# A hybrid attention layer on eight cores: earlier row squares and norm transposes, and a third block of K on the first half of x

## What was changed

- The first third-block columns (128 of them) come with the first weights, so that on each half of the first 128 rows of x the program multiplies three blocks of K and not two; `k_second(0, 2)` goes. The load `third_early` goes, its columns travel in `first_w` and `first_b`. The warm-up is 9 matmuls and not 7 ahead of the first load.
- Rows 4 to 7 of x are loaded between the other loads, and all row squares, the root and the reciprocal come before the index query is copied. `norm_rows(0)` and `norm_rows(1)` stand three to four blocks of K sooner.
- ScalarE rounds the index keys (VectorE did). ScalarE's order of roundings and relus changes, and of the logits 3, 4 and 5, 6 are issued in pairs.
- At the end the product with the post gains stays in PSUM, and the last 256 columns are scaled by ScalarE and added to the residual by GpSimd.
- All inputs lie in one DRAM tensor, in the order of their loads. Some semaphores are merged. Tasks of ScalarE in the search start up to two steps sooner.

```diff
-WARM_UP = 7, 1
+WARM_UP = 9, 1
...
-ACT_TASKS = {3: ["H7"], 5: ["H8"], 6: ["H9"], 8: ["H10"], 10: ["P"], 11: ["H11"], 13: ["L0"], 14: ["L1"], 16: ["Q"], 17: ["V0"], 19: ["V1"], 20: ["V2"], 22: ["V3"],
+ACT_TASKS = {1: ["H7"], 3: ["H8"], 5: ["H9"], 7: ["H10"], 9: ["P"], 10: ["H11"], 13: ["L0"], 14: ["L1"], 16: ["Q"], 17: ["V0"], 19: ["V1"], 20: ["V2"], 22: ["V3"],
...
-                sp.dma_start(first_a[:, W_A], t_in["first_w"]).then_inc(S["first_w_loaded"], 16)
+                sp.dma_start(first_w0[:], t_in["first_w"]).then_inc(S["first_w_loaded"], 16)
                 sp.dma_start(first_b[:, X_B], t_in["x_first"]).then_inc(first_loaded[1], 16)
-                sp.dma_start(unit_raw(2)[:, EARLY], t_in["third_early"]).then_inc(early_loaded, 16)
...
                 sp.dma_start(iqraw[:, IQ_HALVES[0]], t_in["w_iq"]).then_inc(iq_w_loaded[0], 16)
+                load_rows(4)
                 sp.dma_start(iqraw[:, IQ_HALVES[1].start:], t_in["w_iq_tables"]).then_inc(iq_w_loaded[1], 16)
-                sp.dma_start(unit_raw(2)[:, THIRD_REST], t_in["third_rest"]).then_inc(unit_loaded[2], 16)
                 for a, table in enumerate((rotC, rotS)):
                     sp.dma_start(table[0:ROT, :], t_in["rot"][a][0:ROT, :]).then_inc(S["ki_tables_loaded"], 16)
+                load_rows(5)
+                sp.dma_start(unit_raw(2)[:, THIRD_REST], t_in["third_rest"]).then_inc(unit_loaded[2], 16)
+                load_rows(6)
+                load_rows(7)
                 sp.dma_start(unit_raw(3)[:, THIRD], t_in["third"]).then_inc(unit_loaded[3], 16)
-                for t in range(4, TILES):
-                    load_rows(t)
...
+            for a in range(2):
+                raw, hi, lo = third_w(a)
+                pool.wait_ge(S["early_hi"], a + 1)
+                g.tensor_tensor(lo, raw, hi.bitcast(F32), ALU.subtract).then_inc(S["early_lo"], 1)
...
+            pool.wait_ge(S["residual_loaded"], 32)
+            pool.wait_ge(S["last_scaled"], 1)
+            g.tensor_tensor(oS[:, LAST_COLS], oS[:, LAST_COLS], xr[:, LAST_COLS], ALU.add).then_inc(S["last_ready"], 1)
...
-                for cb in range(2):
+                for cb in range(3):
+                    if cb == 2:
+                        pe.wait_ge(S["early_hi"], 1)
                     mm(k_bank(cb, n), w_hi[cb], xh[:, 0, cols], start=True, stop=False)
...
-            k_second(0, 2)
...
             k_second(2, 2)
+            pe.wait_ge(S["ident_ready"], 2)
+            norm_rows(0)
             k_second(3, 2)
...
             i.then_inc(S["qiT_psum"], 1)
+            norm_rows(1)
             k_second(4, 2)
             k_second(5, 2)
-            k_second(6, 2, (0,))
-            norm_rows(0)
-            k_second(6, 2, (1,))
-            norm_rows(1)
+            k_second(6, 2)
...
-            logits(3)
...
             k_second(0, 3, (0,))
+            logits(3)
             logits(4)
+            k_second(0, 3, (1,))
             logits(5)
-            k_second(0, 3, (1,))
             logits(6)
...
+            def norm_out(n):
+                act.wait_ge(S["rbc_psum"], n + 1)
+                A(rbc[:, half[n]], pb[7], ACT.Copy).then_inc(S["rbc_ready"], 1)
+
+            def round_key(n):
+                act.wait_ge(S["ki_rope"], 3 + n)
+                A(kiH[0:HD, half[n]], kk[0:HD, half[n]], ACT.Copy).then_inc(S["ki_hi"], 1)
...
             round_iq(0)
+            square_rows(4)
+            round_iq(1)
...
-            round_iq(1)
-            for n, cols in ((2, THIRD_REST), (3, THIRD)):
...
-            square_rows(4)
             square_rows(5)
+            round_second(2, THIRD_REST)
+            square_rows(6)
+            square_rows(7)
...
+            round_second(3, THIRD)
             act.wait_ge(S["iq_psum"], 1)
...
+            round_fourth(2)
+            norm_out(0)
+            round_fourth(3)
             act.wait_ge(S["qiT_psum"], 1)
             A(qiH[:].rearrange("p h s -> p (h s)"), pb[2], ACT.Copy).then_inc(S["qi_hi"], 1)
...
+            norm_out(1)
             for n in range(2):
...
+                round_key(n)
+            round_unit(4)
+            relu(0)
+            round_unit(5)
+            relu(1)
+            relu(2)
+            act.wait_ge(S["r_psum"], 1)
+            A(rb[:], pb[7][:, 0:OWN], ACT.Copy).then_inc(S["r_ready"], 1)
+            relu(3)
...
+            A(oS[:, LAST_COLS], out_psum(2), ACT.Copy, scale=rstdo[:]).then_inc(S["last_scaled"], 1)
             act.wait_ge(S["out_ready"], 2)
+            act.wait_ge(S["last_ready"], 1)
...
-            for n in range(2):
-                cols = slice(n * HALF, (n + 1) * HALF)
-                V.scalar_tensor_tensor(oS[:, cols], oS[:, cols], rstdo[:], xr[:, cols], ALU.mult, ALU.add).then_inc(S["out_ready"], 1)
+            for part, (_, cols) in enumerate(OUT_PARTS[0:2]):
+                V.scalar_tensor_tensor(oS[:, cols], out_psum(part), rstdo[:], xr[:, cols], ALU.mult, ALU.add).then_inc(S["out_ready"], 1)
...
+    memory = nc.dram_tensor("inputs", (sum(sizes),), F32, kind="ExternalInput").ap()
```

More of the change, by code:

```diff
@@ L86 @@
 HALVES = 3
-EARLY = slice(0, 2 * P)
 FIRST_X = slice(0, 2 * P)
@@ L96, in parts @@
     return [slice(a, b) for a, b in zip(at, at[1:])]
-GAIN_A, X_A, KI_A, W_A = parts(KB, HALF, HD, FIRST)
-X_B, KI_B, W_B = parts(HALF, 3 * HD, FIRST)
+GAIN_A, X_A, KI_A = parts(KB, HALF, HD)
+X_B, KI_B, W_B = parts(HALF, 3 * HD, FIRST + P)
 IQ_HALVES = parts(KB // 2 * IQC, KB // 2 * IQC)
 IQ_TABLES = parts(KB * IQC, KB, RH, RH)[1:]
+LOAD_ORDER = ("first_a", "first_w", "x_first", "first_b", "x_second", "first_rest", "xT", "w_ki", "x_rows", "w_iq", "w_iq_tables", "third_rest", "third",
+              "fourth", "rot", "admit", "own_T", "taps", "units", "post_gains")
 KI_PARTS = (slice(0, 1), slice(1, 4), slice(4, 8))
@@ L145 @@
 OUT_PARTS = ((0, slice(0, HALF)), (1, slice(HALF, HALF + 2 * P)), (5, slice(HALF + 2 * P, DM)))
+LAST_COLS = OUT_PARTS[-1][1]
 LOGITS = [(h, n) for h in range(IH) for n in range(2)]
@@ L201, in build @@
         junk_high, _, _ = place("junk_high", [P, SEQ], BF16, o_kd)
-        first_a, _, e = place("first_a", [P, W_A.stop], F32, o_key)
+        first_a, _, e = place("first_a", [P, KI_A.stop], F32, o_key)
         first_b, _, e = place("first_b", [P, W_B.stop], F32, e)
@@ L205, in build @@
         gain = first_a[:, GAIN_A]
+        first_w0, _, _ = place("first_w0", [P, FIRST + P], F32, o_rbc)
         kt, _, _ = place("kt", [P, SEQ], I32, o_kd)
@@ L280, in build @@
         pb = [banks[:, b, :] for b in range(8)]
-        names = """ki_tables_loaded tables_loaded xg_loaded xo_loaded adm_loaded adm2_loaded taps_loaded xr_loaded gP_loaded
+        names = """ki_tables_loaded tables_loaded conv_loaded xo_loaded adm_loaded adm2_loaded residual_loaded
             wi_first ramp first_w_loaded ki_swapped stored consts_ready ident_ready x_hi x_lo wi_hi wi_lo iqw_hi iqw_lo
@@ L329, in first_w, with third_w @@
         def first_w(a):
-            raw = (first_a[:, W_A], first_b[:, W_B])[a]
+            raw = (first_w0[:], first_b[:, W_B])[a][:, 0:FIRST]
             return raw, whi[:, 0, a * FIRST:(a + 1) * FIRST], wlo[:, 0, a * FIRST:(a + 1) * FIRST]
+        def third_w(a):
+            raw = (first_w0[:], first_b[:, W_B])[a][:, FIRST:FIRST + P]
+            return raw, unit_hi(2)[:, a * P:(a + 1) * P], unit_lo(2)[:, a * P:(a + 1) * P]
         def iq_raw(a):
@@ L483, in _ @@
                     sp.dma_start(unit_raw(n)[:, FOURTH], t_in["fourth"][n - 2]).then_inc(second_loaded[n], 16)
+                load_unit(4)
                 sp.wait_ge(S["iq_psum"], 1)
                 sp.dma_start(adm[:], t_in["admit"]).then_inc(S["adm_loaded"], 16)
-                load_unit(4)
                 load_unit(5)
@@ L507, in _ @@
                     sp.dma_start(table[ROT:P, :], t_in["rot"][a][ROT:P, :]).then_inc(S["tables_loaded"], 16)
-                sp.dma_start(xg[:], t_in["own_T"]).then_inc(S["xg_loaded"], 16)
-                sp.dma_start(taps[:], t_in["taps"]).then_inc(S["taps_loaded"], 16)
+                sp.dma_start(taps[:], t_in["taps"]).then_inc(S["conv_loaded"], 16)
+                sp.dma_start(xg[:], t_in["own_T"]).then_inc(S["conv_loaded"], 16)
                 gather_k(0)
@@ L530, in _ @@
                         sp.wait_ge(S["own_psum"], 6)
-                        sp.dma_start(xr[:], t_in["x_rows"][SEQ - P:SEQ, :]).then_inc(S["xr_loaded"], 16)
+                        sp.dma_start(xr[:], t_in["x_rows"][SEQ - P:SEQ, :]).then_inc(S["residual_loaded"], 16)
                     if kind == "gP":
-                        sp.dma_start(gP[:], t_in["post_gains"].to_broadcast((P, DM))).then_inc(S["gP_loaded"], 16)
+                        sp.dma_start(gP[:], t_in["post_gains"].to_broadcast((P, DM))).then_inc(S["residual_loaded"], 16)
                 sp.wait_ge(S["out_ready"], 1)
@@ L581, in _, with split_fourth @@
```

(133 more changed lines are left out.)

10 lines of the change are left out of this document (3 added, 7 removed).

## The program it belongs to

```python
def reference(x, norm_pre_g, w_in, conv_w, w_out, norm_post_g):
    xn = rms_norm(x, norm_pre_g[l])
    proj = jnp.einsum("bsd,dp->bsp", xn, w_in[l])
    (h, b_gate, c_gate, z_conv, q, k, v, z_attn, q_idx, k_idx, w_idx) = jnp.split(proj, split_idx, axis=-1)
    y_conv = short_conv_mixer(h, b_gate, c_gate, conv_w[l]) * jax.nn.silu(z_conv)
    q, k = rope on the first 16 of 64 dims of every head; q_idx, k_idx likewise
    # per query: score = sum over 4 index heads of w_idx * relu(q_idx . k_idx * IDX_DIM ** -0.5)
    # among admissible keys, keep the 256 best, then softmax attention on them
    o = sparse_indexed_attention(q, k, v, q_idx, k_idx, w_idx, pos, top_k)
    y_attn = o * jax.nn.silu(z_attn)
    y = jnp.einsum("bsm,md->bsd", jnp.concatenate([y_conv, y_attn], axis=-1), w_out[l])
    return x + rms_norm(y, norm_post_g[l])
```

## The kernel as it stood

| | before |
|---|---|
| time, median of 3 | 188.9 us (188.85 to 188.95) |
| time of the profiled execution | 188.74 us |
| its span, slowest core | 186.9 us |
| spans of all cores | 185.9 to 186.9 us |
| TensorE (PE) busy | 178.8 us, 96% |
| VectorE (DVE) busy | 127.3 us, 68% |
| ScalarE (ACT) busy | 127.8 us, 68% |
| GpSimd (POOL) busy | 115.9 us, 62% |
| TensorE on the chain that ended last | 90% of the span |

### Its profile

One profiled execution on the slowest core, in us unless ns is written; L12 is line 12 of the kernel. 1 busy time (PEld: TensorE's weight loads), 2 busy tenths in 40 slices (PEclk: granted clock), 3 DMA queues, 4 the chain that ended last, 5 costly groups with the idle time before them and its releaser, 6 DMA issues.

```text
span 186.9 us, 2864 instructions; the slowest of 8 cores (185.9 to 186.9 us)
## 1 busy us (share of the span) xinstructions
PE 178.8 (96%) x970; PEld 151.3 (81%) x970; DVE 127.3 (68%) x321; ACT 127.8 (68%) x227; POOL 115.9 (62%) x72
## 2 busy tenths in 40 slices
PE   7799999999989999999999999999999999999980
PEld 7588888898768888888888888999878878889960
DVE  1455832369878988778898978915367888696453
ACT  4377775475587678876687787249638889998460
POOL 2222200070792968899949999539993787899900
PEclk9999999999999999999999999999999999999999
DMA  5999999958992555648657069995546564691003
GB/s 126 261 335 328 341 348 295 363 166 211 305 250 70 162 174 153 166 73 274 184 89 250 1 170 297 328 309 193 159 146 235 196 204 168 232 334 75 0 4 112
DMA packets 13871, 37.79 MB, mean 202 GB/s; under 512 B 1808, under 2 KB 4496, under 8 KB 13856
## 3 DMA queue, kind: packets, MB, share of 16 engines
q1 hardware_dynamic: 13712, 37.34, 64.5%
q10 hardware_dynamic: 144, 0.26, 0.4%
HBM read 34.39 MB, written 0.52 MB: 187 GB/s over the span
## 4 chain that ended last, share of the span: by engine, by line
PE 90%; DMA 3%; ACT 2%; DVE 1%; issue 1%; SPq 0%; DVEq 0%; ACTq 0%
PE banks L642 20%; PE banks L644 20%; PE banks L643 20%; PE banks L775 8%; PE banks L947 4%; PE banks L932 4%; PE banks L921 3%; DMA first_b<-x_first 3%; PE banks L730 1%; PE banks L729 1%; PE banks L719 1%; PE banks L715 1%; PE banks L713 1%; PE banks L796 1%; PE banks L797 1%; ACT banks L1065 1%
## 5 line engine op out<-in xcount | busy, mean ns | idle before, releaser
L553 POOL TENSOR_TENSOR wlo<-wraw,whi 128x1024 fp32r<-128x1024 f32 x18 | 43.0, 2401 | 18.2 <-ACT whi L986 18.2
L642 PE MATMUL banks<-whi,xh 128*128 128x512 f32 x72 | 28.1, 391 | 0.0
L644 PE MATMUL banks<-whi,xl 128*128 128x512 f32 x72 | 28.0, 390 | 0.0
L643 PE MATMUL banks<-wlo,xh 128*128 128x512 f32 x72 | 28.0, 389 | 0.0
L986 ACT ACTIVATE whi<-wraw 128x1024 fp32r<-128x1024 f32 x20 | 20.8, 1052 | 6.5 <-DMA wraw<-units 6.5
L553 POOL TENSOR_TENSOR more_lo<-more_raw,more_hi 128x1024 fp32r<-128x1024 f32 x9 | 21.4, 2394 | 5.2 <-ACT more_hi L986 5.2
L642 PE MATMUL banks<-xh,whi 128*128 128x512 f32 x52 | 20.5, 395 | 0.0
L643 PE MATMUL banks<-xl,whi 128*128 128x512 f32 x52 | 20.3, 390 | 0.0
L644 PE MATMUL banks<-xh,wlo 128*128 128x512 f32 x52 | 20.3, 390 | 0.0
L1107 ACT ACTIVATE junk_low<-key,cand 128x512 bf16<-128x512 f32 (+1 forms) x16 | 13.3, 829 | 6.7 <-DVE cand L1351 4.9
L1107 ACT ACTIVATE junk_high<-key,cand 128x512 bf16<-128x512 int16 (+1 forms) x16 | 12.3, 770 | 5.6 <-DVE cand L1351 4.2
(11 more groups left out here) (237 smaller groups left out, 469.3 us busy)
## 6 DMA issues: line engine op xcount, KB each, us to landing
wraw<-units SPq DMA_DIRECT2D x24, 512.0 KB, 5.1
more_raw<-units SPq DMA_DIRECT2D x9, 512.0 KB, 5.3
rows<-x_rows SPq DMA_DIRECT2D x8, 512.0 KB, 16.2
xraw<-xT SPq DMA_DIRECT2D x6, 512.0 KB, 11.1
whi_raw<-units SPq DMA_DIRECT2D x4, 512.0 KB, 6.7
adm<-admit SPq DMA_DIRECT2D x2, 512.0 KB, 5.1
iqraw<-w_iq_tables SPq DMA_DIRECT2D x1, 532.0 KB, 19.5
iqraw<-w_iq SPq DMA_DIRECT2D x1, 520.0 KB, 17.5
```

Of the source, the lines that this page charges most:

```text
L553: g.tensor_tensor(unit_lo(n), unit_raw(n), unit_hi(n).bitcast(F32), ALU.subtract).then_inc(S["w_lo"], 1)
L642: mm(acc, lh, rh, start=first, stop=False)
L643: mm(acc, lh, rl_, start=False, stop=False)
L644: return mm(acc, ll, rh, start=False, stop=last)
```

## On the chip

The edit cost 1.2% of the run time.

| | before | after |
|---|---|---|
| median of 6 runs each | 188.96 us | 191.52 us |
| lowest and highest | 188.85, 190.09 us | 190.45, 193.41 us |
| slowest core of the profiled run | 186.9 us (core 7) | 190.0 us (core 2) |
| fastest core of the profiled run | 185.9 us | 186.3 us |
| ScalarE (ACT) busy, slowest core | 127.8 us | 130.1 us |

The ratio of the times is 1.0116, with a 95% interval of 1.0089 to 1.0144: the changed kernel is slower by about 2.2 us. The ratios leave out two slow executions, the highest of these six and one of 213.01 us in a later experiment. The cores lay within 1.0 us of each other before and lie within 3.7 us now.

What follows compares the result with a forecast made beforehand. TensorE was taken to bound the kernel, with 178.8 us of matmuls staying; gains of 0.5 (start), 0.6 (middle) and 0.1 us (tail) sum to 1.2 us, less about 0.1 for new waits: 187.8 us, range 187.2 to 188.5.

Steps and rivals of the forecast that it cites:

- 0.5 us at the start: Start: eleven matmuls, not eight, ahead of the wait for x's second half; next step near 10.8, not 11.36: 0.5 us gained.
- The wait of 1.0 us: Start: TensorE's wait for the second half of x's first rows, one of two waits the change could win back.
- At the end: Tail: ScalarE's copy of 256 columns and GpSimd's sum stand beside 1.1 us of VectorE: 0.1 us gained.
- The norm sooner: Middle: the norm's root done near 40, not 44.3; TensorE comes to the first transposes near 41.9.
- The 0.6 us wait at a logit: Middle: TensorE's wait for a logit bank VectorE frees late goes, as first logits are added about a microsecond sooner: 0.6 us.
- ends sooner, where nothing waits for it: Middle: the search ends sooner after the earlier logits, but nothing waits for its end; no gain or cost counted.
- about 0.1 for small new waits: Whole kernel: about 0.1 us taken off the 1.2 us sum of gains for small new waits.
- The rival named ahead: First norm transposes: late last rows of x hold TensorE 2 us, index query copied late: 189.6 us; slower given 0.07.

## Review

### Why the prediction was wrong

The prediction was 187.8 us, faster by 1.1 us; the kernel became slower by about 2.2 us (ratio 1.0116).

- **The start and the end.** The prediction had 0.5 us at the start, from three blocks of K ahead of the wait for x's second half. Measured, the second row block of x begins at 10.8 us on the mean of the cores and not at 11.1 us: 0.3 us. The wait of 1.0 us that the term was taken from was that of one core; on the others it was none to 0.7 us. At the end it had 0.1 us; from the last reciprocal to the end of the span it is 4.1 us on the mean of the cores and was 4.4 us: 0.3 us. Both terms had the right sign and together came to the 0.6 us predicted, which is in part luck, as one was too large and the other too small.
- **The norm sooner.** Its root was to be done near 40 us with no wait for TensorE. It starts at 40.8 to 43.0 us, by cores (43.4 to 44.1 us before). On the slowest core the load of the last rows of x landed only at 41.7 us, and TensorE waited 0.4 us for the norm. The 0.6 us wait at a logit was to go with it; it went on the slowest core, while two other cores kept one of 0.6 and 0.9 us.
- **The step that failed.** The prediction said that the search for the threshold "ends sooner, where nothing waits for it", and so gave no price to ScalarE's tasks in it, though the change moved them ahead by one or two steps. VectorE rests 4.57 us behind the mask in the kernel before, which looks like slack. But TensorE's second convolution input waits for V blocks that VectorE finishes only after the mask. In the kernel before that left the search 0.8 us on the slowest core, and 0.3 to 1.1 us by cores.
- **The main cause of the loss.** ScalarE does half of the search's counting and, between the counts, rounds weight units (blocks of 512 KB). Moved ahead, it waits inside the search for units 7 and 10, which are loaded only when TensorE has freed their places: 1.42 and 2.70 us on the slowest core, where units 7 to 10 had no wait before. The search grew from 57 us (56.7 to 57.5) to 58.1 to 60.4 us, and TensorE then waited for the V blocks behind it, on all eight cores, by 0.8 us on the slowest after other waits. The same one line, the list of ScalarE's tasks in the search, put into the kernel before with nothing else changed, cost 1.0 us by the medians and 1.3 us by the ratio (190.09 against 189.07 us, ratio 1.0067, 1.0044 to 1.0089). Taken back in the changed kernel, it gave back about 1.3 us (190.06 us, ratio 1.0045, against 1.0116), and the wait for the V blocks was gone on all cores.
- **A second term that was too small.** The prediction took off "about 0.1 for small new waits". On the slowest core TensorE's new waits came to 3.2 us: 1.0 us for the remainders of units 10 and 11, 1.0 us for the sum of the index keys, 0.8 us for the V blocks and 0.4 us for the norm.
- **The rest, 0.9 us and what had been hoped for.** Its waits are again for late loads. With the tasks put back alone, TensorE stood 1.8 us on the slowest core for the sum of the index keys, whose copies ScalarE made behind a late load, and ScalarE still waited 0.6 to 2.2 us in the search for units 10 and 11, where it was 0.3 to 1.0 us in the kernel before. With unit 5's rounding taken back from among the relus of the index logits as well (VectorE had stood 1.55 us there on one core) the ratio was 1.0029, an interval of 1.0 to 1.0058. With the copies of the index keys' sums ahead of the late loads too it was 1.0012 (0.9992 to 1.0033), not to be told from the kernel before. The intervals of these steps overlap, so how the 0.9 us divides is not settled. The new order of the loads was put back in no run, so its share is not known.
- **Why the gain did not show even then.** TensorE is 0.3 us ahead at the start, but with these three taken back the slowest core had a median span of 187.7 us, against 187.3 us for the kernel before. The search took 56.5 to 59.0 us by cores, since ScalarE waited 0.2 to 2.7 us for units 10 and 11. Yet it is not what holds TensorE: no core waited for the V blocks any more. On the two slowest cores of the profiled execution TensorE waited 0.9 and 0.7 us for the remainder of unit 10 (on the first also of unit 11), and unit 10 had landed 6.4 and 6.6 us after its issue. On the other cores, where it took 4.5 to 6.0 us, TensorE had no such wait. That these waits take the lead away is read from this one execution; no run made unit 10 land sooner. Why unit 10 lands up to 6.7 us after its issue, where no load of units 7 to 10 took over 4.9 us before, stays open.
- **The rival named ahead.** The strongest way to a slower kernel had been late rows of x and a long wait at the norm's transposes, 189.6 us. The late load came, and it stands first in the chain that ended last on the slowest core. The wait was 0.4 us there and not 2 us, but TensorE had already stood 1.0 us for the sum of the index keys.
- **The single input tensor** is not the cause: with separate tensors again the changed kernel took 191.87 us (ratio 1.0154, 1.0108 to 1.0200, beside 1.0116, 1.0089 to 1.0144).

### What to carry to other kernels

Before moving a task ahead on an engine, ask what it waits for and what stands behind it in that engine's list: a task that waits for a load, put into a chain of small dependent steps, charges its wait to the chain. Here 3.7 us more of such waits made the search 3.4 us longer on the slowest core. The slack of a long side chain is read at the first instruction that really depends on it (here V blocks finished after the mask), not from the idle time of the engine that runs it. With eight cores that wait for loads of differing speed, look at the waits of every core: the slowest sets the time, and a schedule that is ahead on the fastest core (185.3 against 185.9 us with the tasks and unit 5 put back) can lose on the slowest (187.8 against 187.3 us).

### What the runs showed of the hardware

VectorE's fill of 64x512 elements took 0.42 us before and 1.07 us beside a GpSimd subtraction of 1.28 us; GpSimd's 128x1 step took 0.23 us before and 1.20 us beside VectorE's multiplications. With GpSimd's work moved away they were 0.42 and 0.23 us again. This agrees with the Trainium skill, page "SBUF — State Buffer", section "SBUF: two separate sides", by which VectorE, in a two-port mode or with two inputs in SBUF, shares a pair of ports with GpSimd, and the one that holds them does so for a whole instruction while the other is blocked. Undoing the overlap did not change the kernel's time (ratio 1.0018 with it undone, 1.0012 without).

The same 512 KB loads landed 3.2 to 4.9 us after issue before the change and 3.2 to 6.7 us after it in the stretch of units 7 to 10. In the six executions of the changed kernel five different cores were the slowest.
